# Twelve ring buffers and three rounded copies in place of eleven and four, in a two-layer streaming encoder

**Profile.** How to read it: one execution, slowest core, us unless ns; L and a number is a source line. 1 busy time by engine, 2 the same in 40 slices (tenths; PEclk the granted TensorE clock), 3 DMA queues, 4 the chain that set the end, 5 groups by cost and what they waited for, 6 DMA issues and landing times.

```text
span 692.5 us, 8492 instructions; the slowest of 8 cores (685.3 to 692.5 us)
## 1 busy us (share of the span) xinstructions
PE 673.2 (97%) x3395; PEld 543.2 (78%) x3395; DVE 546.4 (79%) x466; ACT 479.1 (69%) x493; POOL 62.6 (9%) x89
## 2 busy tenths in 40 slices
PE   6999999999999999999999999999799999999996
PEld 4888888888787677788888788888587777788885
DVE  2686776644777677999998799886798689999984
ACT  4965556444595667798777797666777696887762
POOL 1312400000360000010000100000430000000000
PEclk9999999999999999999999999999999999999999
DMA  8999996666369976999999999999999999999950
GB/s 245 324 323 319 329 321 219 224 212 218 119 207 322 292 237 209 327 293 324 337 336 337 335 331 336 332 339 331 337 328 329 338 335 320 298 333 342 340 178 30
DMA packets 29735, 200.58 MB, mean 290 GB/s; under 512 B 4432, under 2 KB 4592, under 8 KB 5872
## 3 DMA queue, kind: packets, MB, share of 16 engines
q1 hardware_dynamic: 27584, 196.46, 85.7%
q0 software_dynamic: 2112, 3.58, 1.7%
HBM read 198.71 MB, written 1.54 MB: 289 GB/s over the span
## 4 chain that ended last, share of the span: by engine, by line
PE 83%; DVE 8%; DMA 5%; issue 2%; ACT 1%; SPq 0%; DVEq 0%
PE ps L386 43%; PE ps L392 21%; PE ps L401 10%; DMA raw<-weights 4%; DVE w_lo L1034 3%; DMA hh<-x_halo 2%; PE ps L467 1%; PE ps L638 1%; PE ps L436 1%; PE ps L636 1%; PE ps L410 1%; DVE y_gain L1089 1%; PE ps L671 1%; PE ps L686 1%; ACT w_hi L776 1%
## 5 line engine op out<-in xcount | busy, mean ns | idle before, releaser
L1034 DVE TENSOR_TENSOR w_lo<-raw,w_hi 128x2048 fp32r<-128x2048 f32 x186 | 423.0, 2300 | 75.6 <-ACT w_hi L776 75.3
L776 ACT CAST w_hi<-raw 128x2048 fp32r<-128x2048 f32 x186 | 351.8, 1914 | 99.7 <-PE ps L392 38.9
L386 PE MATMUL ps<-w_hi,x_hi 128*128 128x512 f32 (+1 forms) x576 | 215.8, 390 | 0.0
L386 PE MATMUL ps<-w_hi,x_lo 128*128 128x512 f32 (+1 forms) x576 | 208.3, 377 | 0.0
L392 PE MATMUL ps<-w_lo,x_hi 128*128 128x512 f32 (+1 forms) x576 | 146.6, 379 | 0.8 <-DVE w_lo L1034 0.8
L386 PEld LDWEIGHTS ps<-w_hi,x_hi 128*128 128x128 f32 x576 | 109.3, 191 | 19.4 <-issue 0.7
L386 PEld LDWEIGHTS ps<-w_hi,x_lo 128*128 128x128 f32 x576 | 109.2, 190 | 17.7
L392 PEld LDWEIGHTS ps<-w_lo,x_hi 128*128 128x128 f32 x576 | 102.9, 189 | 21.0 <-DVE w_lo L1034 1.6
L386 PE MATMUL ps<-w_hi,midt_hi 128*128 128x512 f32 x176 | 69.8, 397 | 0.0
L386 PE MATMUL ps<-w_hi,midt_lo_t 128*128 128x512 f32 x176 | 69.5, 395 | 0.0
L279 POOL PARTITION_BROADCAST g_row<-sc x12 | 13.7, 1141 | 407.4 <-DVE h L1095 299.7
(11 more groups left out here) (196 smaller groups left out, 552.0 us busy)
## 6 DMA issues: line engine op xcount, KB each, us to landing
raw<-weights SPq DMA_DIRECT2D x186, 1024.0 KB, 14.7
h<-x_main SPq DMA_DIRECT2D x1, 512.0 KB, 4.2
att<-k_ext POOLq DMA_DIRECT2D x4, 128.0 KB, 7.1
vx<-v_ext POOLq DMA_DIRECT2D x2, 256.0 KB, 9.9
o_kvp<-kvp POOLq DMA_DIRECT2D x2, 256.0 KB, 9.4
o_y<-h SPq DMA_DIRECT2D x2, 256.0 KB, 2.1
hh<-x_halo SPq DMA_DIRECT2D x1, 256.0 KB, 11.3
b_main<-band_main POOLq DMA_DIRECT2D x1, 256.0 KB, 13.0
```

Source lines behind the costliest of these rows:

```text
L386: pe.matmul(out, xs(part, k), column(hi, c, k, cols), start=first and part == 0, stop=False)
L776: act.copy(w_hi[c % NHI][:, 0:n], raw[c % NR][:, 0:n]).then_inc(hi_made, 1)
L1034: dve.tensor_tensor(w_lo[c % NR][:, 0:n], raw[c % NR][:, 0:n], w_hi[c % NHI][:, 0:n].bitcast(F32), ALU.subtract).then_inc(lo_made, 1)
```

**Starting point.**

- time, median of 3 runs: 688.97 us (688.04 to 708.66)
- profiled execution: its time, span of its slowest core: 694.33 us, 692.5 us
- spans of the eight cores: 685.3 to 692.5 us
- busy: TensorE, weight load, VectorE, ScalarE: 97%, 78%, 79%, 69%
- weights read: 198.71 MB, 289 GB/s over the span
- `w_hi` L776, ScalarE, 128x2048: x186, mean 1914 ns
- `w_lo` L1034, VectorE, 128x2048: x186, mean 2300 ns
- idle of VectorE ahead of `w_lo`, mostly for `w_hi`: 75.6 us
- chain of waits: PE, DVE, DMA: 83%, 8%, 5% of the span

**Reference program.**

```python
def _layer(h, ...):
    h = h + 0.5 * _rmsnorm(_swiglu(_rmsnorm(h, g[0]), f1g, f1u, f1d), g[1])
    m, ... = _mixer(_rmsnorm(h, g[2]), ...)
    h = h + _rmsnorm(m, g[3])
    h = h + 0.5 * _rmsnorm(_swiglu(_rmsnorm(h, g[4]), f2g, f2u, f2d), g[5])

def _swiglu(x, w_gate, w_up, w_down):
    return (jax.nn.silu(x @ w_gate) * (x @ w_up)) @ w_down
...
def _mixer(u, ...):
    proj = u @ w_in          # pool, q, k, v, conv B, C, x, three gates
    ...
    merged = (gates[:, :, 0] * (y_pool @ w_branch[:a0])
              + gates[:, :, 1] * (y_att @ w_branch[a0:a1])
              + gates[:, :, 2] * (y_conv @ w_branch[a1:]))
    return merged @ w_out, ...
```

**Modification.** The ring gets twelve buffers and the rounded copies become three; `AHEAD` is 3, and `SEAM_LO` of an FFN 1. In the first mixer TensorE uses the halo's x with the first two chunks right behind the third chunk's main pass, and with the third and fourth behind the fourth's; before, all four came behind the fourth. ScalarE rounds the halo's x ahead of the fourth chunk, and VectorE splits it ahead of the fourth chunk's low part.

```diff
-NR, NHI = 11, 4
+NR, NHI = 12, 3
-AHEAD, MID_LO = 4, 3
-SEAM_LO = {"ffn": 2, "mix": 1}
+AHEAD, MID_LO = 3, 3
+SEAM_LO = {"ffn": 1, "mix": 1}
@@ tensor, mixer
+                    def front_halo(at, bh):
+                        for i in range(2):
+                            halo_pass(c0 + at + i, accumulate(bh, BANK, KQ * i, KD), xh_of(KQ * i)).then_inc(chunk_used, 1)
+
                     front = [(C_KVP, 0, 4), (C_CX, 1, 5)]
                     for at, b, bh in front:
                         for i in range(2):
...
                                 if at == C_CX and i == 0:
                                     turn_hh(s)
+                                    pe.wait_ge(xh_lo_made, s + 1)
+                                    front_halo(C_KVP, 4)
                     if halo:
-                        pe.wait_ge(xh_lo_made, s + 1)
-                        for at, b, bh in front:
-                            for i in range(2):
-                                halo_pass(c0 + at + i, accumulate(bh, BANK, KQ * i, KD), xh_of(KQ * i)).then_inc(chunk_used, 1)
+                        front_halo(C_CX, 5)
@@ scalar, mixer
                         his(c0 + C_CX + 1)
                         yh_stat()
+                        xh_tiles(s)
                         his(c0 + C_CX + 2)
-                        xh_tiles(s)
@@ vector, mixer
                         add_yh()
-                        los(c0 + C_CX + 2)
+                        los(c0 + C_CX + 1)
                         xh_gain(s)
                         xh_tiles(s)
+                        los(c0 + C_CX + 2)
```

**After the run.** The edit cost 6.0% of the run time.

The changed kernel takes 729.52 us (729.12 to 730.0), the kernel before 688.5: a ratio of 1.060, 95% interval [1.0587, 1.0613]. That is 41 us more; 6 us more were forecast.

The account below looks back on a forecast made before the run. The prediction took TensorE, busy 97% of the span, to set the pace. It summed 689 + 7 (first mixer's seam) + 2.5 (shorter lead in each mixer, last seam) - 4 (ring) = 694.5 us, range 687 to 702.

Parts of the forecast that it names:

- the first mixer's start: First mixer's seam: low parts and the halo's x come later with nothing to hide it, together 7 us more.
- the starving at the second mixer's start: Second mixer's start: TensorE starves behind 25.69 us of weights; one more chunk in store is about 3.1 us there.
- the ring: Weight buffers: one more chunk in store relieves the starved second mixer's start, about 3.1 us, with the clock perhaps 4 us.
- one chunk less of lead: Each mixer, where ScalarE and VectorE turn to the attention: the shorter lead of the rounding costs 1 us each.
- its three parts, 4.5, 2.5 and 0.5: First mixer's seam: low parts about 4.5 us later, halo's x some 2.5 us, fourth chunk's rounding awaiting a copy 0.5 us.
- the one between the two middle FFNs: Seam between the two middle FFNs: its cost is absorbed by the starved transfers.
- The 4 us that I gave the twelfth buffer: Second mixer's start: gain from one more chunk in store, about 3.1 us, with the clock perhaps 4 us.

**Why the prediction was wrong.**

**What was right.** I forecast that the kernel gets slower, that the first mixer's start pays for the change, and that the starving at the second mixer's start (25.7 us of weight transfers on the chain of the kernel before) goes away. It does: ScalarE's waits for weights fall from 26.2 us to 4.5. That it does so by the twelfth buffer, as I reasoned, is not shown (see the ring below).

**The step that failed: one chunk less of lead was priced at 1 us for each mixer.** The shorter lead is the main cause of the loss. With the lead shortened from four chunks to three and nothing else changed but the low part at the seam that goes with it, eleven buffers and four copies kept, the cores 4 to 7 of one chip went from 709.3 us to 742.6; the whole change took them to 741.0. With a lead of four, the new order of the halo and one low part less at the seam took 719.0, and the same with a lead of three 746.1: 27.1 us for the lead by itself. On another chip that last step took the slowest core from 756.0 us to 777.2. Both chips granted a lower clock than that of the result, at which the lead was not shortened alone.

At the clock of the result the traces show where it acts. The first passes over the fifth chunk of the two mixers, in the kernel before and then in the changed one (start us, us, engine, line):

```profile
199.14 0.39 PE L386 MATMUL ps<-w_hi,x_hi 128*128 128x512 f32 x1
...
505.48 0.39 PE L386 MATMUL ps<-w_hi,x_hi 128*128 128x512 f32 x1
```

```profile
210.57 0.39 PE L386 MATMUL ps<-w_hi,x_hi 128*128 128x512 f32 x1
...
531.38 0.39 PE L386 MATMUL ps<-w_hi,x_hi 128*128 128x512 f32 x1
```

From there to the mixer's end the first mixer takes 105.3 us in place of 91.5 and the second 91.8 in place of 83.3: 13.8 and 8.6 us more, where I had put 1 us each. I had given no row for that 1 us, and had not looked at what ScalarE and VectorE do in the mixer between two chunks. In the kernel before, behind the second softmax, this is how the two engines come back to the weights (timeline: start us, us, engine, line):

```profile
247.78 0.22 ACT L969 ACTIVATE soft<-soft 128x4 f32<-128x4 f32 x1
...
248.70 3.73 ACT L776 CAST w_hi<-raw 128x2048 fp32r<-128x2048 f32 x2
250.66 4.49 DVE L1034 TENSOR_TENSOR w_lo<-raw,w_hi 128x2048 fp32r<-128x2048 f32 x2 [2.08 <-ACT w_hi L776]
```

and in the changed kernel at the same place (the last line is from the mixer's end):

```profile
259.68 0.21 ACT L972 ACTIVATE soft<-soft 128x4 f32<-128x4 f32 x1
...
260.53 1.20 PE L392 MATMUL ps<-w_lo,x_hi 128*128 128x512 f32 x4 [1.47 <-DVE w_lo L1037]
260.60 3.72 ACT L779 CAST w_hi<-raw 128x2048 fp32r<-128x2048 f32 x2
...
262.55 4.49 DVE L1037 TENSOR_TENSOR w_lo<-raw,w_hi 128x2048 fp32r<-128x2048 f32 x2 [2.08 <-ACT w_hi L779]
262.57 0.79 PE L386 MATMUL ps<-w_hi,x_hi 128*128 128x512 f32 x1 [0.84 <-ACT w_hi L779]
...
303.13 1.76 PE L392 MATMUL ps<-w_lo,x_hi 128*128 128x512 f32 x4 [3.07 <-DVE w_lo L1037]
```

Both times VectorE idles 2.08 us for ScalarE. Before, a chunk more was ready and TensorE went through; now it waits 1.47 us for a low part and 0.84 us for a rounded copy. At the mixer's end it waits 3.07 us, while VectorE puts the merged branches together. An unchanged wait of another engine came onto the path because the store in front of it shrank by one chunk.

**What I left out: the clock behind a wait.** On the slowest core the granted clock fell to 0.50, the lower of TensorE's two levels (1.2 of 2.4 GHz), behind those two waits (the changed kernel, stretches: start:end, length, then busy of PE, PEld, DVE, ACT, POOL; clock, DMA share, GB/s):

```profile
260.00:265.00 5.00, 3.63 (x18) 2.53 (x18) 2.92 (x3) 4.32 (x6) 0.00 (x0) 0.76 0.53 208
265.00:270.00 5.00, 5.00 (x25) 3.74 (x22) 2.29 (x3) 0.53 (x2) 0.00 (x0) 0.50 0.39 161
270.00:275.00 5.00, 5.00 (x29) 4.06 (x27) 0.75 (x1) 2.83 (x5) 0.00 (x0) 0.72 0.04 8
```

TensorE is busy all through 265 to 275 us, at half speed for most of it (0.50, then 0.72). The Trainium skill, page "TensorE: Matmul & The Clock Gate", section "What's actually happening", names these two levels and calls the lower one the state of an idle or cold array; the trace agrees on the level (0.50). The fall did not come on every core. All eight idle 2.2 to 2.3 us from 255 to 265 us; on cores 2, 3 and 6 the clock stayed at 1.00, TensorE did 44 or 45 matmuls from 265 to 270 us where the slowest core did 25, and their first mixer took 135.2 to 136.4 us where the slowest core's took 141.1. That is still some 20 us above the 115.6 of the kernel before, so in the first mixer the fall at this place is the smaller part.

Between the two profiles idle time grew by 18.4 us and busy time, for the same 3395 matmuls, by 17.3. An estimate of the part of the lower clock, from stretches of 5 us (busy time times what the granted clock lacks to 1.00), gives 13.9 us in the changed kernel and 4.0 before: some 10 of the 17.3 us. The rest of the busy time is not split here; four matmuls behind a wait take 1.20 us at full clock, and 1.07 in a stream. That the slow work is a cost and not a mere sign is shown by warming matmuls put ahead of four of the waits (at the first mixer's start for the second chunk's low part and for the halo's x, and in each mixer ahead of the first output chunk): they brought 4.7 us back (724.8 us against 729.5), and the first mixer's start fell from 35.9 us to 31.7. The rest of the slow work was not undone by an experiment.

**The first mixer's start: right in kind, too small.** I gave 7 us (its three parts, 4.5, 2.5 and 0.5, make 7.5); it is 11.8 (35.9 us against 24.0 from the first warming matmul to the fifth chunk). The order was as forecast: the second chunk's low part behind the halo's update, then the halo's x with nothing beside it, for which TensorE idled 4.78 and 2.16 us. The forecast had no slow matmuls behind them; the kernel with warming matmuls, which has the low part and the halo's x as late and no slow clock there, has 7.6 us (31.7 less 24.0).

**The FFNs' seams.** I had the one between the two middle FFNs hidden by the transfers. FFN 2 and FFN 3 each took about 1.5 us more. With the later start ScalarE hardly waits for weights, so there may have been nothing left to hide behind; no run separates this.

**The ring.** The second mixer's start, from the first warming matmul to the fifth chunk, became 2.4 us shorter (17.7 us against 20.1). The 4 us that I gave the twelfth buffer can't be told from the delay: a later TensorE also needs the weights later. On the chips of lower clock ScalarE waited 3.0 to 4.7 us in all for weights on core 6 with eleven buffers, with a lead of four and with one of three, so the starving can end without a twelfth. With eleven buffers and three copies a kernel at a lower clock took 777.25 us and with eleven and four 777.23, so the third copy as such costs nothing there; what the twelfth buffer alone brings at the clock of the result was not run.

**What to carry to other kernels.**

In this kernel a lead that was nearly enough in the FFNs (1.5 us more) was too short in the mixers (13.8 and 8.6 us). So size it by the longest other task that an engine turns to, not by the mean: count, at each place where ScalarE or VectorE leaves the stream, the time until the next prepared chunk is there, and compare it with the chunks in store. When a buffer is moved from a prepared stage to a raw one, look at which stage was the one that just held. And price a new wait of TensorE at its length, with slow matmuls behind it as a second case.

**What the runs showed of the hardware.**

Two waits of TensorE of 1.47 and 0.84 us, in a stretch of small matmuls of the attention, were followed by some 10 us at a lower clock on five of the eight cores of one execution (0.50 to 0.59 at 265 to 270 us), and by none on the other three (1.00). In the second mixer of the slowest core waits of 1.42 and 0.34 us were followed by a clock of 1.00, and so was one of 0.82 us at the first mixer's start in the kernel before.

On another chip the two middle FFNs of four variants of the changed kernel ran at a granted clock of 0.81 to 0.84, and the kernel before took 751.55 us there in place of 688.5. The Trainium skill, page "TensorE: Matmul & The Clock Gate", section "Seeing it yourself", describes a limit of 13/16, which is 0.81, for a whole die once three of its cores run dense matmuls. The traces of that chip agree on the level; on the chip of the result, with all eight cores at work, the same FFNs ran at 1.00 in both kernels, so there the measurement differs from the rule. On the slower chip filling two of the waits brought nothing that the intervals show, where on one with the clock of the result filling four of them brought the ratio from 1.060 to 1.053; the two fillings are not the same, but a part that matters at one clock may not be seen at another.
